# Centring the values as they are turned, moving group-norm work to GpSimd and S5 output products into the last chunk, in a two-layer hybrid decoder trunk

## The edit

The tokens of the S5 inputs `UIN` are stored tap by tap (`(l b)` for `(b l)`), so that the moving operand of a matmul that reads one tap is contiguous; VectorE writes this order and undoes it in the last product. The values are turned by a matmul against `CENTRE = IDENT - BONES64` in place of `IDENT`, which takes the mean over a head out of them; the recurrence is linear in the values, so its outputs have mean zero, and the six pairs of mean matmuls with their six subtractions go. Squares are taken by GpSimd per chunk instead of by ScalarE per tile; the norm's bias is added to the bonus by GpSimd during the chunks, and GpSimd adds their sum to the normed tiles. The six bonus matmuls and products move from ahead of the first chunk into its levels, and in that chunk the first group's removal comes behind the levels. S5's first output tile is computed in two parts inside the last chunk, and the copies of the taps' weights move there too. The tail's order of work and PSUM banks is new, and one ScalarE table set with log and exp is loaded ahead of the chunks.

```diff
-        UIN4 = UIN[:, :, :].rearrange("p s (b l) -> p s l b", l=S5_L)
+        UIN4 = UIN[:, :, :].rearrange("p s (l b) -> p s l b", l=S5_L)
...
+                po.wait_ge(S("w_used"), 22)
+                po.tensor_tensor(CENTRE[:, :], IDENT[:, :], BONES64[:, :], ALU.subtract).then_inc(S("centre"), 1)
...
+                def squared(c):
+
+                    t = slice(C * c, min(C * c + C, T))
+                    for g in range(2):
+                        po.wait_ge(S(f"rec_cp{g}"), 3 * (c + 1))
+                    po.tensor_tensor(AA[:, :, t], KK[:, :, t], KK[:, :, t], ALU.mult).then_inc(S("gn_sq"), 1)
...
                     if back:
+                        po.wait_ge(S("bonus"), PAIRS)
+                        for m in range(PAIRS):
+                            po.tensor_scalar(SIG[:, m, 0:T], SIG[:, m, 0:T], PRM[:, PC_LNB + m:PC_LNB + m + 1], None, ALU.add)\
+                                .then_inc(S("gn_b"), 1)
+                        for c in range(5):
+                            squared(c)
...
+                for c in range(5, CHUNKS):
+                    squared(c)
+                po.wait_ge(S("gn_b"), PAIRS)
+                for m in range(PAIRS):
+                    po.wait_ge(S("gn_w"), m + 1)
+                    po.tensor_tensor(KK[:, m, 0:T], KK[:, m, 0:T], SIG[:, m, 0:T], ALU.add).then_inc(S("gn_out"), 1)
...
-                pe.wait_ge(S("s5_ucp"), 2)
-                for m in range(PAIRS):
-                    pe.wait_ge(S("rk"), m + 1)
-                    if some(m - 1):
-                        pe.wait_ge(S("bonus"), m - 1)
+                def bonus(m):
+
+                    if m == 0:
+                        pe.wait_ge(S("rk"), PAIRS)
+                    else:
+                        pe.wait_ge(S("bonus"), m)
                     for h in range(2):
-                        x = mm(BK[:, 4 + 2 * (m % 2) + h, 0:HT], BONES[:, :], SIG[:, m, h * HT:h * HT + HT])
+                        x = mm(BK[:, 6 + h, 0:HT], BONES[:, :], SIG[:, m, h * HT:h * HT + HT])
                     x.then_inc(S("bonus_mm"), 1)
...
-                            x = mm(BK[h, b, C * (k + 2):C * (k + 3)], (b_t, k_t, v_t)[k - 2][h], IDENT[h, h])
+                            x = mm(BK[h, b, C * (k + 2):C * (k + 3)], (b_t, k_t, v_t)[k - 2][h], (IDENT, IDENT, CENTRE)[k - 2][h, h])
...
+                            pe.wait_ge(S("bonus"), PAIRS)
...
+                def states_out(t, taus):
+                    b = 2 * t
+                    if t == 0:
+                        pe.wait_ge(S("s5_out"), 1)
+                        pe.wait_ge(S("kt_cp"), 8)
+                    else:
+                        pe.wait_ge(S("gn_ln"), PAIRS - 1)
+                    for tau in taus:
+                        o = lambda r: BK[r, b + tau // 2, S5_NB * (tau % 2):S5_NB * (tau % 2) + S5_NB]
+                        for sigma in range(tau + 1):
+                            mm(o(slice(0, P)), KT[t][:, tau - sigma, :], UIN4[:, t, sigma, :], sigma == 0, False, check=True)
+                        for i in range(2):
+                            for q in range(4):
+                                h = slice(32 * q, 32 * q + 32)
+                                x = mm(o(h), CPW[:, tau + 1, i, P * t + 32 * q:P * t + 32 * q + 32],
+                                       U[:, i, 4 * t + q, 0:S5_NB], False, i == 1, check=True)
+                    if tau == S5_L - 1:
+                        x.then_inc(S("s5_ymm"), 1)
...
-                pe.wait_ge(S("bonus"), PAIRS)
                 for p in range(PAIRS):
                     products(0, p)
+                bonus(0)
...
-                    for g in range(1 if not short else 0, 2):
+                        if c == 0:
+                            bonus(n + 1)
+                    for g in range(1 if c and not short else 0, 2):
...
+                states_out(0, (0, 1))
                 for g, q in pairs:
                     solved_pair(CHUNKS - 1, SHORT_LEVELS, g, q)
+                states_out(0, (2, 3))
                 for g in range(2):
                     last_stepped(CHUNKS - 1, g)
...
-                pe.wait_ge(S("rec_cp0"), 3 * CHUNKS)
-                pe.wait_ge(S("rec_cp1"), 3 * CHUNKS)
-                pe.wait_ge(S("kt_cp"), 8)
-
-                def mean(m):
-                    if some(m - 1):
-                        pe.wait_ge(S("gn_d"), m - 1)
-                    for h in range(2):
-                        x = mm(BK[:, 4 + 2 * (m % 2) + h, 0:HT], BONES64[:, :], KK[:, m, h * HT:h * HT + HT])
-                    x.then_inc(S("gn_mean"), 1)
-
                 def variance(m):
-                    pe.wait_ge(S("gn_sq"), m + 1)
+                    if m == 0:
+                        pe.wait_ge(S("rec_cp0"), 3 * CHUNKS)
+                        pe.wait_ge(S("rec_cp1"), 3 * CHUNKS)
+                        pe.wait_ge(S("gn_sq"), CHUNKS)
                     if some(m - 1):
                         pe.wait_ge(S("gn_ln"), m - 1)
                     for h in range(2):
-                        x = mm(BK[:, 2 * (m % 2) + h, 0:HT], BONES64[:, :], AA[:, m, h * HT:h * HT + HT])
+                        x = mm(BK[:, 2 + 2 * (m % 2) + h, 0:HT], BONES64[:, :], AA[:, m, h * HT:h * HT + HT])
                     x.then_inc(S("gn_var"), 1)
...
                 def gate(m):
                     if m == 0:
-                        pe.wait_ge(S("gn_d"), PAIRS)
+                        pe.wait_ge(S("post_in"), 16 * 2)
                     elif m == 1:
-                        pe.wait_ge(S("gn_ln"), PAIRS)
+                        pe.wait_ge(S("s5_y"), 1)
                     else:
                         pe.wait_ge(S("mx"), m - 1)
                     for h in range(2):
-                        x = mm(BK[:, 6 - 4 * (m % 2) + h, 0:HT], G2[:, P * m:P * m + P], RKV[:, 19, h * HT:h * HT + HT])
+                        x = mm(BK[:, 6 - 6 * (m % 2) + h, 0:HT], G2[:, P * m:P * m + P], RKV[:, 19, h * HT:h * HT + HT])
                     x.then_inc(S("gate_mm"), 1)
...
-                def states_out(t):
-                    for tau in range(S5_L):
-                        o = lambda r: BK[r, 4 - 4 * t + tau // 2, S5_NB * (tau % 2):S5_NB * (tau % 2) + S5_NB]
-                        for sigma in range(tau + 1):
-                            mm(o(slice(0, P)), KT[t][:, tau - sigma, :], UIN4[:, t, sigma, :], sigma == 0, False, check=True)
...
+                def gated_states(t):
+                    if t == 0:
+                        pe.wait_ge(S("s5_gelu"), 2)
+                        pe.wait_ge(S("gn_ln"), PAIRS)
+                    for h in range(2):
+                        for k in range(2):
+                            x = mm(BK[:, 4 - 2 * t + h, 0:HT], GLW[:, k, P * t:P * t + P], UIN[:, k, h * HT:h * HT + HT],
+                                   k == 0, k == 1)
+                    x.then_inc(S("glu_mm"), 1)
 
                 for m in range(3):
-                    mean(m)
-                for m in range(PAIRS):
                     variance(m)
...
                 gate(0)
                 gate(1)
-                pe.wait_ge(S("s5_out"), 1)
-                pe.wait_ge(S("gn_d"), PAIRS)
-                states_out(0)
-                states_out(1)
+                for m in range(3, PAIRS):
+                    variance(m)
+                states_out(1, range(S5_L))
                 gate(2)
                 gate(3)
-                pe.wait_ge(S("s5_gelu"), 2)
-                for t in range(2):
-                    if t:
-                        pe.wait_ge(S("glu_sg"), 1)
-                    for h in range(2):
-                        for k in range(2):
-                            x = mm(BK[:, 4 + h, 0:HT], GLW[:, k, P * t:P * t + P], UIN[:, k, h * HT:h * HT + HT],
-                                   k == 0, k == 1)
-                    x.then_inc(S("glu_mm"), 1)
-                    if t == 0:
-                        gate(4)
+                gated_states(0)
+                gate(4)
+                gated_states(1)
                 gate(5)
-                pe.wait_ge(S("s5_y"), 2)
+                pe.wait_ge(S("mx"), PAIRS)
...
+                act.preload_act_table_set("natural_log_exp_and_others")
...
-                    if short:
+                    if short or c == 0:
                         removed(c, 0)
-                    else:
+                    if not short:
...
-                def squared(m):
-                    act.wait_ge(S("gn_d"), m + 1)
-                    fn(AA[:, m, 0:T], KK[:, m, 0:T], ACT.Square).then_inc(S("gn_sq"), 1)
...
                 def log_variance(m):
                     act.wait_ge(S("gn_var"), m + 1)
-                    fn(halves(RS6[:, m, :]), bk(2 * (m % 2), 2), ACT.Ln, bias=EPS[:, 1:2]).then_inc(S("gn_ln"), 1)
-                for m in range(2):
-                    squared(m)
+                    fn(halves(RS6[:, m, :]), bk(2 + 2 * (m % 2), 2), ACT.Ln, bias=EPS[:, 1:2]).then_inc(S("gn_ln"), 1)
+
+                def inverse_deviation(m):
```

(140 more changed lines are left out.)

## The computation

```python
def rwkv7_step(state, inp):
    r_t, w_t, k_t, v_t, kk_t, ka_t = inp
    sa = jnp.einsum('bhvk,bhk->bhv', state, -kk_t)
    state = (state * w_t[:, :, None, :] + sa[..., None] * ka_t[:, :, None, :]
             + v_t[..., None] * k_t[:, :, None, :])
    return state, jnp.einsum('bhvk,bhk->bhv', state, r_t)

# in rwkv7_mix, behind the scan:
    mean = jnp.mean(y, axis=-1, keepdims=True)
    var = jnp.mean((y - mean) ** 2, axis=-1, keepdims=True)
    y = ((y - mean) * lax.rsqrt(var + GN_EPS) * ln_w.reshape(RWKV_HEADS, RWKV_HEAD_DIM)
         + ln_b.reshape(RWKV_HEADS, RWKV_HEAD_DIM))
    bonus = jnp.sum(r * k * r_k, axis=-1, keepdims=True) * v
    return (y + bonus).reshape(bsz, length, RWKV_DIM) * g

# in s5_mix, h_re and h_im being the scanned states:
    y = (jnp.einsum('gcn,blgn->blgc', c_re, h_re)
         - jnp.einsum('gcn,blgn->blgc', c_im, h_im)).reshape(bsz, length, S5_DIM)
    y = jax.nn.gelu(y + d_skip * uf)
    return y * jax.nn.sigmoid(y @ glu_w + glu_b)

# in reference, layer 0:
            mix = jnp.concatenate([a_out, b_out], axis=-1) @ even_w_out[i]
        h = h + mix.astype(h.dtype)
```

## Baseline

| What | Before |
|---|---|
| Time, median of 3 (lowest to highest) | 1551.03 us (1549.85 to 1552.6) |
| Profiled execution's own time; its span | 1551.88 us; 1550.2 us |
| TensorE matmul busy; weight load busy | 1475.7 us (95%); 1385.0 us (89%) |
| VectorE; ScalarE; GpSimd busy | 867.2 us; 693.6 us; 118.6 us |
| Chain that ended last, share of TensorE | 89% |
| TensorE busy, 186.1 to 208.0 us (first chunk) | 7.52 of 9.90, 5.44 of 6.00, 5.07 of 6.00 us |
| TensorE busy, 357 to 369 us (end of the last chunk) | 4.20 of 6.00, 4.76 of 6.00 us |
| TensorE busy, 369 to 411 us (behind the chunks) | 13.53 of 14.00, 17.00 of 17.00, 7.97 of 11.00 us |
| Granted TensorE clock, mean of the span | 0.998 |
| ScalarE table loads at 180.47, 373.60, 381.80, 388.75 us | 1.28 us each |

### One profiled run, no edit

One profiled execution on the slowest core, in us unless ns is written; L12 is line 12 of the kernel. 1 busy time (PEld: TensorE's weight loads), 2 busy tenths in 40 slices (PEclk: granted clock), 3 DMA queues, 4 the chain that ended last, 5 costly groups with the idle time before them and its releaser, 6 DMA issues.

```text
span 1550.2 us, 39380 instructions
## 1 busy us (share of the span) xinstructions
PE 1475.7 (95%) x16474; PEld 1385.0 (89%) x16474; DVE 867.2 (56%) x1487; ACT 693.6 (45%) x1120; POOL 118.6 (8%) x257
## 2 busy tenths in 40 slices
PE   8999977778999999999999999999899999999998
PEld 7899877677799999999999999955699999999886
DVE  5678844453656676665333544366456667665222
ACT  5556243345445444443223687377535434443111
POOL 1450194030000000000000000000000000000000
PEclk9999999999999999999999999999999999999999
DMA  5223000001123323323332222320023332333331
GB/s 158 68 60 92 22 5 4 5 4 34 41 86 91 95 84 91 94 82 107 91 97 66 78 81 82 93 103 1 15 82 95 95 95 84 92 95 107 93 93 73
DMA packets 210749, 113.67 MB, mean 73 GB/s; under 512 B 8032, under 2 KB 207410, under 8 KB 210642
## 3 DMA queue, kind: packets, MB, share of 16 engines
q1 hardware_dynamic: 210034, 109.93, 24.5%
q10 hardware_dynamic: 608, 2.16, 0.4%
HBM read 109.95 MB, written 2.13 MB: 72 GB/s over the span
## 4 chain that ended last, share of the span: by engine, by line
PE 89%; ACT 4%; issue 3%; DVE 3%; SPq 1%; DMA 0%; DVEq 0%; ACTq 0%
PE BK L668 86%; PE BK L1246 2%; ACT XB L1304 1%; ACT PTT L1304 1%; SPq L398 0%; ACT L1304 0%; DVE WLO L1817 0%; DVE SS L1817 0%; ACT ALL L1304 0%; ACT WHI L1304 0%; PE BK L1180 0%; ACT PR L1304 0%; DMA PRAW<-in_ffn_conv_b_dram 0%; DVE MQA L1817 0%; DVE TM L1817 0%
## 5 line engine op out<-in xcount | busy, mean ns | idle before, releaser
L1817 DVE TENSOR_TENSOR WLO<-RAW,WHI 128x1024 fp32r<-128x1024 f32 (+1 forms) x182 | 236.2, 1298 | 135.8 <-ACT WHI L1304 134.8
L1304 ACT ACTIVATE WHI<-RAW 128x1024 fp32r<-128x1024 f32 (+1 forms) x182 | 202.6, 1113 | 224.4 <-PE BK L668 223.5
L668 PE MATMUL BK<-YNH,WHI 128*128 128x264 f32 (+1 forms) x1216 | 248.2, 285 | 0.0
L668 PE MATMUL BK<-YNL,WHI 128*128 128x264 f32 (+1 forms) x1216 | 247.4, 285 | 0.0
L668 PE MATMUL BK<-YNH,WLO 128*128 128x264 f32 (+1 forms) x1216 | 247.4, 285 | 0.0
L668 PE MATMUL BK<-XNH,WHI 128*128 128x258 f32 (+1 forms) x1056 | 216.3, 286 | 0.6 <-DVE XNL L1824 0.6
L668 PE MATMUL BK<-XNH,WLO 128*128 128x258 f32 (+1 forms) x1056 | 213.5, 284 | 0.0
L668 PE MATMUL BK<-XNL,WHI 128*128 128x258 f32 (+1 forms) x1056 | 213.0, 283 | 0.0
L668 PEld LDWEIGHTS BK<-YNH,WHI 128*128 128x128 f32 x1216 | 189.2, 188 | 0.3 <-issue 0.2
L668 PEld LDWEIGHTS BK<-YNL,WHI 128*128 128x128 f32 x1216 | 188.6, 188 | 0.0
L668 PEld LDWEIGHTS BK<-YNH,WLO 128*128 128x128 f32 x1216 | 188.2, 189 | 0.0
(11 more groups left out here) (299 smaller groups left out, 2252.8 us busy)
## 6 DMA issues: line engine op xcount, KB each, us to landing
RAW<-in_ffn_w_up_dram SPq DMA_DIRECT2D x88, 512.0 KB, 3.9
RAW<-in_ffn_w_down_dram SPq DMA_DIRECT2D x32, 704.0 KB, 4.7
RAW<-in_odd_w_in_dram SPq DMA_DIRECT2D x24, 512.0 KB, 3.9
RAW<-in_even_w_in_dram SPq DMA_DIRECT2D x22, 512.0 KB, 3.9
CB<-cum_dram SPq DMA_DIRECT2D x8, 528.0 KB, 8.3
RAW<-in_even_w_out_dram SPq DMA_DIRECT2D x8, 512.0 KB, 4.2
RAW<-in_odd_w_out_dram SPq DMA_DIRECT2D x8, 512.0 KB, 4.1
XIN<-in_x_dram ACTq DMA_DIRECT2D x4, 512.0 KB, 5.7
```

The costliest lines, as they stand in the source:

```text
L668: return pe.matmul(o, l, r, start=start, stop=stop, skip_group_check=check)
L1304: return nc.scalar.activation(o, i, f, **kw)
L1817: return nc.vector.tensor_tensor(o, x, y, op)
```

## Measured

The edit hardly moved the run time (-0.39%).

| | Before | Changed |
|---|---|---|
| Time, median of 7 runs each (lowest to highest) | 1552.6 us (1549.85 to 1554.88) | 1546.12 us (1545.34 to 1548.64) |
| Ratio to before, 95% interval | | 0.9961 (0.995 to 0.9972) |
| Profiled execution: time; span | 1551.88 us; 1550.2 us | 1548.59 us; 1546.9 us |
| TensorE matmul; VectorE; ScalarE; GpSimd busy | 1475.7; 867.2; 693.6; 118.6 us | 1466.3; 863.8; 688.8; 143.4 us |

The change is faster by 6.5 us of medians; 1535 us (1528 to 1542) was forecast. The profiled execution of the changed kernel is one of its slower ones, so the two traces differ by 3.3 us only.

A forecast was written before the change was run, and what follows sets the result against it. TensorE's in-order list was taken to set the end, so savings there arrive whole: minus 13 behind the chunks, plus 3.5 in the last chunk, minus 3 input products, minus 3.5 bonus, sum minus 16, so 1535 us (1528 to 1542).

The forecast's parts named there:

- 5 us of idle for the GELU: Behind the recurrence, TensorE idles 5 us because the GELU of S5's second output waits for VectorE, itself waiting for gate 2.
- Input products: Ahead of the chunks, 16 rounds in 7.80 us fall from 0.49 to about 0.29 us each: minus 3 us.
- Bonus moved into the first chunk: Bonus matmuls (6.09 us) and a us of waiting leave ahead of the chunks; about 3.5 us return inside: minus 3.5.
- First output tile in the last chunk: Of 5.3 us of matmuls moved into the last chunk, about 3 are paid, as it has 1.8 us idle in 6.
- Behind the recurrence: From the mean matmuls' place behind the chunks to the first projection matmul, 28.5 us in place of 41.5: minus 13.
- 22 us of matmuls: Left behind the chunks: six variances 6, gates 6, S5's second output 5.3, GLU 4, start 0.7 us.
- 1 us of stalls: Behind the chunks, 1 us of later TensorE stalls was added to the matmuls and the idle.
- The rival: GpSimd's serial additions and squares, bonus banks and strided VectorE writes make TensorE wait more: 1556 us; slower by over 0.2%: 0.02.

## Afterwards

### Why the forecast was wrong by three fifths

The direction was right and the time was not: 16 us were forecast, 6.5 came. The main cause of the gain that was measured is the tap-by-tap layout of the S5 inputs, which alone gives a ratio of 0.9971 to the kernel before (about 4.5 us), where the whole change gives 0.9961 (about 6 us). Moving the bonus matmuls wins about 2 us more and the place of S5's first output tile loses 3.4; if these add, some 3 us are left for the centring, the new squares and the new tail order, which were not run by themselves. The main cause of the shortfall is the order of two pieces of work. S5's second GELU stands so late in the in-order lists of VectorE and ScalarE that TensorE idles 5.15 us and then runs at a granted clock of 0.63, and S5's first output tile was put where the recurrence has to wait for it. With only these two orders altered the kernel takes 1536.24 us (ratio 0.9891). That this is the time forecast for the change is in part luck: the forecast had 5 us of idle for the GELU in it, which this kernel does without.

- **Input products, minus 3 us: the term was right, what it buys was not.** They fell from 7.80 to 3.88 us. But the next matmuls wait for VectorE's decay factors, which are ready at 178.1 us (178.0 us before), so TensorE reached them at 178.28 us and stood idle for most of the time between. One record of a tap matmul took 415 ns before and 276 ns when contiguous. The Trainium skill ("SBUF — State Buffer", section "Door 1: The DMA port swizzle") says that SBUF is read in lines of 16 bytes and that an access that crosses to a new line pays. The trace agrees, as taps four float32 apart are 16 bytes apart.
- **Bonus moved into the first chunk, minus 3.5 us (7 leave ahead of it, 3.5 come back in it): too high by about 1.5.** With the six matmuls back ahead of the chunk the ratio is 0.9975 for 0.9961, about 2 us. The cost inside the chunk was sized well: 3.3 us more from VectorE's first operation of its first level to the first state update (26.77 for 23.49 us). The step that failed is that 7 us would leave: TensorE then waits for VectorE, and the first level starts 6.9 us earlier than before, where this term and the input products asked for 10. In this trace the granted clock is also 0.50 from 178.3 to 184 us. In two others with the same instructions there it is 1.00, and the first level starts 8.7 and 8.8 us earlier. So by these traces about 1.3 of the missing 3.1 us are the wait, and the rest is the clock.
- **First output tile in the last chunk, "about 3 us are paid" of 5.3: wrong.** All were paid: 8.49 us from one ScalarE copy to the recurrence's end, and 3.10 us with the tile behind it. The idle share of a stretch (1.8 us in 6) was taken as room. It consists of short waits, the longest 1.22 us in the last 12 us of the recurrence before, and the tile's two parts are 2.3 and 3.2 us long. TensorE works in order, so the next step of the recurrence stands behind a whole part. Moved behind the recurrence, the tile makes the kernel about 3.4 us faster (0.9939).
- **Behind the recurrence, 28.5 us for 41.5: the step that missed most.** It took 33.1 us. (The terms, 22 us of matmuls, 5 of idle and 1 of stalls, add up to 28, not 28.5.) The work and the wait for the GELU were right: 5.15 us came for 5, and without the waits and the lower clock some 20.9 us of the 33.1 are left (an estimate from these rows), for 22. In place of 1 us of stalls came four things. The 24 records of GLU and last gates behind the idle took 8.55 us for 5.5 at full clock, 3 us. The wait for the last squares on GpSimd is 1.01 us, ScalarE's last copy included, and the wait for the gate weights 0.34 us. And 2.77 us pass ahead of the projection: the profile puts them down to issue, yet they end with VectorE's split of the first projection weights, at 408.01 us. With the GELU put ahead the same stretch takes 25.0 us and the kernel 1540.05 us, about 7.3 us less.
- **The rival, GpSimd's additions as new waits and slower VectorE writes (1556 us): it did not come to that, but part of it is there.** The additions take 1.30 us each, and TensorE never waits for one directly; for the squares it does, the 1.01 us. But a VectorE operation of 0.70 us takes 1.37 and 1.42 us where it runs beside an addition, and one of these lies on the way to the second GELU, so about 0.7 of the 5.15 us of idle are GpSimd's. No run put the additions back on VectorE. The strided write of a tile takes VectorE 1.09 us for 0.70, and the decay factors come 0.1 us later.
- **What stays open:** the chunks from the first to the last state update took 143.6 us in the trace before and 144.3 to 147.8 us in the seven others. Two traces of one and the same kernel differ by 1.9 us there. Whether the change itself lengthens them, by GpSimd's squares for one, wasn't tried, and neither was the centring by itself.

A wait of TensorE can cost it the clock, and need not. In the changed kernel the granted clock was 0.50, the lower of the two levels, right behind 2.80 us with 0.68 us of matmuls. The Trainium skill ("TensorE: Matmul & The Clock Gate", section "What's actually happening") says that the throttled state is the default and activity lifts it, and this trace agrees. With the tile behind the recurrence it stayed at 1.00 behind 2.80 us with 0.66 us of matmuls. And with the GELU put ahead it stayed at 1.00 behind 2.76 us without a matmul, where with both orders altered it fell behind 2.77 us (0.63 from 396 to 400 us).

### What to carry to other kernels

Idle time that a busy share shows inside a dependent chain is no room for a block of work on an in-order engine; look at the longest single wait, and put the block behind the chain (cutting it to the size of the waits was not tried here). When work on TensorE's path shrinks, look next at who hands it its operands, and put the operation that feeds a later matmul ahead of those that merely could run; price a TensorE gap of several microseconds with slower matmuls behind it (here 5.15 us of gap and 3 us more of matmuls). An addition on GpSimd is not free for VectorE, whose operation beside it took twice its time here. A matmul whose moving operand is strided by 16 bytes can be sped up by storing it in the order in which it is read (here 415 to 276 ns a record).

### What was not expected of the hardware

Inside the chunks TensorE stops at even distances. The waits put down to issue in the timeline of the changed kernel:

```profile
332.50 0.27 PE L690 MATMUL BK<-XB,AT 64*64 64x64 f32 x2 [0.87 <-issue]
336.47 0.27 PE L690 MATMUL BK<-BKV 64*64 64x64 f32 x2 [1.40 <-issue]
340.48 0.27 PE L690 MATMUL BK<-XB,AT 64*64 64x64 f32 x2 [1.35 <-issue]
```

and the work between them by stretch, with one such stretch where the distance is shorter:

```profile
274.76:278.23 3.47, 2.55 (x129) 2.41 (x130) 2.00 (x6) 1.54 (x5) 0.00 (x0) 1.00 0.02 7
332.50:336.47 3.97, 2.57 (x127) 2.43 (x128) 0.36 (x1) 1.50 (x4) 3.81 (x4) 1.00 0.02 4
336.47:340.48 4.01, 2.66 (x128) 2.53 (x129) 2.65 (x6) 1.54 (x5) 3.93 (x4) 1.00 0.02 4
```

Between two stops lie 128 matmul and 128 weight-load records, and they take 3.5 or 4.0 us with some 2.6 us of work in them. The instruction queue moved five packets of 16 KB (0.08 MB) between 322 and 345 us. The Trainium skill ("Runtime: NRT & Kernel Launch", "Instruction fetch mechanics") says that an engine's instructions arrive in blocks of 256, 16 KiB each; count and size agree. That the stops are waits for such blocks is an inference: no run here changed the number of instructions to test it. If they are, they are not hidden here, at 0.87 to 1.40 us a stop.

The second is how much the order of two engines' small operations costs: moving three of them up, one VectorE addition (0.88 us in its two halves) and two GELUs (1.18 us together), was worth 7.3 us, more than the whole change.
